# The MLP's down product by one level of Strassen's scheme, in a phase of its own

## The chip, the cores and the metric

One core of a Trainium2 chip. The metric is device microseconds of one execution, less is better. Four engines matter: TensorE (PE in the profile, its weight loads PEld), VectorE (DVE), ScalarE (ACT) and GpSimd (POOL); SyncE (SP) issues DMAs. Each runs its own stream of instructions in order and waits on semaphores. Matmuls add up in PSUM (8 banks of 128x512 fp32).

## The reference

One decoder layer on 1024 tokens of width 1024: two kinds of attention side by side, cross attention, an MLP, each added to the residual, and a last RMSNorm. The change touches only the MLP, and the end of the kernel behind it:

```python
def _sq_relu_mlp(h, w_up, w_down):        # w_up 1024 x 4096, w_down 4096 x 1024
    a = jax.nn.relu(h @ w_up)
    return (a * a) @ w_down
...
        x = x + _sq_relu_mlp(_rmsnorm(x, g_mlp), w_up, w_down)
    return _rmsnorm(x, g_final)
```

## The kernel before

Every fp32 operand of a product is split into a rounded part (hi, type fp32r) and the rest (lo). A product is three matmuls, hi*hi, hi*lo and lo*hi, in one bank (split_products, L527 to L529). ScalarE makes hi by a copy with rounding, VectorE makes lo = source - hi (lo_part, L1141).

The MLP goes through the 4096 hidden features in 8 groups of 512 (GROUPS). A group (mlp_group, one for each engine) has 8 up tiles and 16 down tiles:

- Up: tile j is 128 features by 512 tokens, 8 steps of the inner dimension, 24 matmuls, in bank psG[j % 2]. ScalarE applies Relu into r_ff, VectorE squares it, ScalarE rounds it into a_hi, VectorE makes a_lo.
- Down: for 8 token tiles and 2 halves of the output columns, 4 inner steps, 12 matmuls into psG[half]; VectorE adds each at once to the residual X, which lives in SBUF (L1477).

SP loads the weights of a group in 8 blocks of 512 KB into two raw buffers (raw_block); ScalarE (block_hi, L965) and VectorE (block_lo) split them into eight slots, placed between the tiles by hand. Group 0 is written out, as it also finishes the norm ahead of the MLP; TensorE runs the others in a loop. In the last group VectorE runs the final norm of a token tile behind its two adds: ScalarE sums squares (sq, L893) and takes the root, VectorE makes the variance, the reciprocal with one Newton step, and the scaled row f_hn (norm_scale, L1162), which SP stores. GpSimd does nothing in this kernel. The order on every engine is written out by hand; tile_done counts tiles finished by TensorE, tile_out tiles taken out of their bank, lo_done finished weight blocks.

Of the kernel before, what the change touches and what calls it, by code (L numbers as in the profile page):

```python
# [151 lines left out]
def hybrid_layer(nc, x, mem, g_mix, w_in, b_forget, w_out, g_xattn, g_mem, w_xq, w_xk, w_xv, w_xo,  # L152
# [8 lines left out]
    def k_rows(w):  # L161
# [3 lines left out]
        k_rows, (w_in, w_out, w_xq, w_xk, w_xv, w_xo, w_up))  # L165
    bias_rows = nc.dram_tensor("bias_rows", (2 * PAIRS, 8, T), f32).ap()
# [73 lines left out]
    r_ff = at("r_ff", [P, 2, HALF], f32, 130)  # L240
    a_hi = at("a_hi", [P, 4, T], f32r, 174)
    a_lo = at("a_lo", [P, 4, T], f32r, 190)

    f_hn = [at(f"f_hn{i}", [P, D], f32, 106 + 4 * i) for i in range(2)]
    f_gain = at("f_gain", [P, D], f32, 114)

    with ExitStack() as ctx:
# [65 lines left out]
        relu_out = sem("relu_out")  # L313
        sq_out = sem("sq_out")
        out_stored = [sem(f"out_stored{i}") for i in range(2)]
# [73 lines left out]
        def _(sp):  # L389
# [115 lines left out]
            with sp.Fori(0, GROUPS) as g:  # L505
                for i in range(8):
                    if i < 4:
                        raw_block(g * 8 + (C_MLP + i), i % 2, w_up_k[:, :, bass.ds(g * HALF + i * P, P)], cols)
                    else:
                        raw_block(g * 8 + (C_MLP + i), i % 2, w_down[bass.ds(g * HALF + (i - 4) * P, P), :], lambda r: r[:])  # L510

            sp.wait_ge(tile_done, G_MLP + (GROUPS - 1) * MLP_TILES + 8)
            gain(4, f_gain, g_final)
            for t in range(TT):
                sp.wait_ge(n_hn, N_F + t + 1)
                sp.dma_start(out_t[t], f_hn[t % 2][:]).then_inc(out_stored[t % 2], 16)
# [4 lines left out]
        @block.tensor
        def _(pe):
# [326 lines left out]
            def mlp_group(g):  # L849
                for j in range(8):  # L850
                    half, c = divmod(j, 4)
                    first = isinstance(g, int)
# [4 lines left out]
                    pe.wait_ge(tile_out, g * MLP_TILES + (G_MLP + j - 1))
                    tok = slice(half * HALF, (half + 1) * HALF)
                    split_products(psG[j % 2][:], [(*col_block(w_hi[MLP_SLOTS[c]], w_lo[MLP_SLOTS[c]], k), act_hi[:, k, tok], act_lo[:, k, tok])
# [3 lines left out]
                for t in range(TT):  # L863
                    for half in range(2):
                        j = 8 + 2 * t + half
                        cs = slice(half * HALF, (half + 1) * HALF)
                        if t == 0 and half == 0:
                            pe.wait_ge(lo_done, g * 8 + (B_BLOCKS + C_MLP + 8))

                        pe.wait_ge(tile_out, g * MLP_TILES + (G_MLP + j - 1))  # L870
                        tok = slice(t * P, (t + 1) * P)
                        split_products(psG[half][:], [(a_hi[:, c, tok], a_lo[:, c, tok], w_hi[MLP_SLOTS[4 + c]][:, cs], w_lo[MLP_SLOTS[4 + c]][:, cs])
                                                      for c in range(4)]).then_inc(tile_done, 1)

            mlp_group(0)
            with pe.Fori(1, GROUPS) as g:
                mlp_group(g)
# [3 lines left out]
        def _(act):  # L881
# [223 lines left out]
            def mlp_group(g, first, last):  # L1105
                for j in range(8):
                    half, c = divmod(j, 4)
                    act.wait_ge(tile_done, g * MLP_TILES + (G_MLP + j + 1))
# [9 lines left out]
                    if half == 0 and not first:  # L1118

                        block_hi(None, MLP_SLOTS[4 + c], g * 64 + 16 * raw_of(C_MLP + 4 + c)[1], c % 2)  # L1120
                    if half == 1 and not last and not first:

                        block_hi(None, MLP_SLOTS[c], g * 64 + 16 * raw_of(C_MLP + 8 + c)[1], c % 2)
                if first:
                    for c in range(4):
                        block_hi(C_MLP + 8 + c, MLP_SLOTS[c])

            mlp_group(0, True, False)
            with act.Fori(1, GROUPS - 1) as g:
                mlp_group(g, False, False)  # L1130
# [412 lines left out]
```

## Time and profile before

| | |
|---|---|
| Median of 3 runs | 1726.22 us (1726.02 to 1728.51) |
| Span of the profiled execution | 1724.9 us, granted clock 0.993 |
| Own time of the profiled execution | the page gives only its span |
| Busy: PE, DVE, ACT, POOL | 1672.5, 729.9, 586.3, 0.2 us |
| MLP with final norm | from about 1016 us to the end |

The page gives busy time of each engine, the span in 40 slices, the groups of instructions by line, and DMA issues with the time until they landed. A matmul's duration there is its latency: matmuls start closer together than they last. "Idle before" is the time an engine stood still ahead of an instruction, with what ended it.

### The profile page before, as it was taken

The page shows a single profiled execution, that of the slowest core. Times are in us where ns is not written, and L with a number is a line of the kernel's source. Part 1 is how long each engine was busy: PE and PEld are TensorE (multiplying, and loading weights), DVE is VectorE, ACT ScalarE, POOL GpSimd, SP SyncE. Part 2 cuts the span into 40 slices and gives each one's busy share as a digit, 9 for nine tenths or more (in the row PEclk, how much of TensorE's full clock was granted, in tenths as well). Part 3 has the DMA queues.
Part 4 walks back from the last instruction along what each step waited for, and adds up shares of the span by engine and source line. Part 5 has one row for each costly group of instructions (what it writes and reads, how often), then busy time and mean ns, then how long its engine had stood idle before and what let it go on. Part 6 is the DMA issues. An engine that isn't in the chain of part 4 may idle for free.

```text
span 1724.9 us, 22386 instructions
## 1 busy us (share of the span) xinstructions
PE 1672.5 (97%) x8592; PEld 1417.7 (82%) x8592; DVE 729.9 (42%) x1371; ACT 586.3 (34%) x1014; POOL 0.2 (0%) x4
## 2 busy tenths in 40 slices
PE   5999999999999799999999999999999999999997
PEld 4788888888888688898888888888888888888886
DVE  6444444444444544652343364342424242424235
ACT  5445545445455542430252242121313130303022
POOL 0000000000000000000000000000000000000000
PEclk9999999999999899999999999999999999999999
DMA  5001110011010331251102012120202020203012
GB/s 187 17 25 27 38 27 16 24 40 27 25 39 13 112 109 37 69 151 49 37 25 74 16 34 62 58 77 13 85 12 85 12 85 12 85 3 94 0 37 97
DMA packets 99972, 87.72 MB, mean 51 GB/s; under 512 B 3984, under 2 KB 87056, under 8 KB 99888
## 3 DMA queue, kind: packets, MB, share of 16 engines
q1 hardware_dynamic: 99904, 86.75, 16.3%
q8 instruction: 51, 0.84, 0.2%
q14 instruction: 17, 0.14, 0.0%
HBM read 82.41 MB, written 4.85 MB: 51 GB/s over the span
## 4 chain that ended last, share of the span: by engine, by line
PE 89%; DVE 4%; ACT 4%; issue 1%; DMA 1%; SPq 0%; DVEq 0%
PE psG L527 18%; PE psG L529 18%; PE psG L528 18%; PE psG L544 15%; PE psO L676 7%; PE psS L625 3%; PE psG L607 2%; PE psS L556 2%; PE psS L555 2%; PE psS L811 1%; PE psS L572 1%; ACT khh L930 1%; PE psG L831 1%; DVE act_lo L1141 1%; DVE w_lo L1141 1%
## 5 line engine op out<-in xcount | busy, mean ns | idle before, releaser
L527 PE MATMUL psG<-act_hi,w_hi 128*128 128x512 f32 x640 | 249.5, 390 | 0.0
L529 PE MATMUL psG<-act_hi,w_lo 128*128 128x512 f32 x640 | 249.0, 389 | 0.0
L528 PE MATMUL psG<-act_lo,w_hi 128*128 128x512 f32 x640 | 249.0, 389 | 0.0
L527 PE MATMUL psG<-w_hi,a_hi 128*128 128x512 f32 x512 | 200.1, 391 | 0.7
L528 PE MATMUL psG<-w_lo,a_hi 128*128 128x512 f32 x512 | 199.3, 389 | 0.0
L529 PE MATMUL psG<-w_hi,a_lo 128*128 128x512 f32 x512 | 199.2, 389 | 0.0
L1110 ACT ACTIVATE r_ff<-psG 128x512 f32<-128x512 f32 x64 | 38.3, 598 | 446.7 <-PE psG L529 446.7
L1141 DVE TENSOR_TENSOR w_lo<-raw,w_hi 128x1024 fp32r<-128x1024 f32 x126 | 154.0, 1224 | 64.7 <-ACT w_hi L965 41.4
L1477 DVE TENSOR_TENSOR X<-X,psG 128x512 f32<-128x512 f32 x128 | 87.9, 687 | 212.9 <-PE psG L529 212.9
L676 PEld LDWEIGHTS psO<-V,pT 128*128 128x128 f32 x1152 | 149.8, 195 | 18.5 <-ACT pT L978 6.4
L965 ACT ACTIVATE w_hi<-raw 128x1024 fp32r<-128x1024 f32 x104 | 108.7, 1049 | 140.2 <-PE psG L529 83.0
L544 PE MATMUL psG<-act_hi,w_hi 128*128 128x512 f32 x368 | 152.8, 415 | 3.5 <-DVE act_lo L1141 3.5
L544 PE MATMUL psG<-act_hi,w_lo 128*128 128x512 f32 x368 | 154.8, 421 | 0.0
L676 PE MATMUL psO<-V,pT 128*128 128x64 f32 x1152 | 146.2, 273 | 4.7 <-ACT pT L978 4.5
L544 PE MATMUL psG<-act_lo,w_hi 128*128 128x512 f32 x368 | 149.6, 406 | 0.0
L978 ACT ACTIVATE pT<-psS 128x1024 f32<-128x1024 f32 (+7 forms) x128 | 83.5, 652 | 187.7 <-PE psS L625 185.0
L529 PEld LDWEIGHTS psG<-act_hi,w_lo 128*128 128x128 f32 x640 | 120.1, 188 | 25.1
L527 PEld LDWEIGHTS psG<-act_hi,w_hi 128*128 128x128 f32 x640 | 120.1, 188 | 24.8
L528 PEld LDWEIGHTS psG<-act_lo,w_hi 128*128 128x128 f32 x640 | 120.1, 188 | 24.8
L1260 DVE CUSTOM_DVE_ANT_0 S<-psS,mask 128x1024 f32<-128x1024 f32 (+7 forms) x128 | 96.8, 756 | 70.0 <-PE psS L556 66.2
L952 ACT ACTIVATE S<-S,row_max 128x1024 f32<-128x1024 f32 (+7 forms) x128 | 99.1, 774 | 76.1 <-DVE row_max L1260 75.8
L527 PEld LDWEIGHTS psG<-w_hi,a_hi 128*128 128x128 f32 x512 | 96.1, 188 | 23.8 <-DVE a_lo L1141 4.1
(148 smaller groups left out, 2396.7 us busy)
## 6 DMA issues: line engine op xcount, KB each, us to landing
raw<-in_w_up_dram SPq DMA_DIRECT2D x32, 512.0 KB, 4.0
raw<-in_w_down_dram SPq DMA_DIRECT2D x32, 512.0 KB, 3.3
raw<-in_w_in_dram SPq DMA_DIRECT2D x22, 512.0 KB, 4.0
X<-in_x_dram SPq DMA_DIRECT2D x8, 512.0 KB, 8.2
raw<-in_w_out_dram SPq DMA_DIRECT2D x8, 512.0 KB, 3.9
raw<-in_w_xk_dram SPq DMA_DIRECT2D x8, 512.0 KB, 3.7
raw<-in_w_xv_dram SPq DMA_DIRECT2D x8, 512.0 KB, 3.7
raw<-in_w_xq_dram SPq DMA_DIRECT2D x8, 512.0 KB, 3.7
```

Source lines behind the costliest of these rows:

```text
L527: nc.tensor.matmul(dst, sh, mh, start=(k == 0), stop=False)
L528: nc.tensor.matmul(dst, sh, ml, start=False, stop=False)
L529: mm = nc.tensor.matmul(dst, sl, mh, start=False, stop=(k == n - 1))
L544: mm = nc.tensor.matmul(psG[j % 2][:], a, b, start=(r == 0), stop=(r == 23))
L625: mm = nc.tensor.transpose(psS[u % 2][:, b * P:(b + 1) * P], S_of(u)[:, b * P:(b + 1) * P], ident[:])
L676: mm = nc.tensor.matmul(psO[:, u % 2, 0:HEAD], pT[:, b * P:(b + 1) * P], V[par][:, b, h * HEAD:(h + 1) * HEAD], start=(b == 0), stop=(b == ...
L952: nc.scalar.activation(S_of(u), S_of(u), ACT.Exp, bias=row_max[:, u % 2:u % 2 + 1], scale=-1.0, accum_out=row_sum[:, u % 2:u % 2 + 1]).the ...
L965: nc.scalar.activation(w_hi[slot][:], raw[i][:], ACT.Copy).then_inc(hi_done, 1)
L978: nc.scalar.activation(pT[:, 0:n], psS[u % 2][:, 0:n], ACT.Copy).then_inc(pT_done, 1)
L1141: nc.vector.tensor_tensor(dst, src, hi.bitcast(f32), ALU.subtract).then_inc(sem_, 1)
L1260: nc.vector.tensor_tensor_reduce(out=S_of(u), in0=psS[u % 2][:, 0:n], in1=mask[:, T - n:T], scale=-1.0, scalar=3.0e38, op0=ALU.add, op1=AL ...
L1477: nc.vector.tensor_tensor(X[:, t, cs], X[:, t, cs], psG[half][:], ALU.add).then_inc(tile_out, 1)
```

## The change

The MLP becomes two phases. In the up phase all 8 groups run their 8 tiles; the squared activations go unrounded from r_ff (now four buffers) to a DRAM tensor a_rows, by DMAs of GpSimd. ScalarE only does the Relu, VectorE only squares. Weights of w_up alternate between two sets of four slots.

In the down phase the inner dimension is cut into 4 groups of 1024 (DOWN_GROUPS). In one group the activations (A, features by tokens) and w_down (B, features by output columns) are 2x2 matrices of 512x512 quarters, 1 MB each, loaded by SP from a_rows and w_down. Strassen's scheme in Winograd's form makes seven products (pos 0 to 6) in place of eight:

| pos | A operand | B operand | goes to |
|---|---|---|---|
| 0 | A11 | B11 | shared, and X(0,0) |
| 1 | A12 | B21 | X(0,0) |
| 2 | S1 = A21 + A22 | T1 = B12 - B11 | X(1,1), X(0,1) |
| 3 | S2 = S1 - A11 | T2 = B22 - T1 | added to shared |
| 4 | S4 = A12 - S2 | B22 | X(0,1); then shared is added to X(0,1) |
| 5 | S3 = A11 - A21 | T3 = B22 - B12 | added to shared; then shared to X(1,0), X(1,1) |
| 6 | A22 | T4 = T2 - B21 | subtracted from X(1,0) |

A product n (28 in all, N_PARTS) is 4 token tiles of 12 matmuls, into four banks (part_bank), odd and even n by turns. GpSimd makes the eight sums of a group, in place (SA, SB, A21, B12; semaphore sums_made). ScalarE rounds the operands of product n+1 (op_hi_out), VectorE makes their low parts (op_lo_out; op_done counts finished operand pairs) and all adds (part_add, share). The operands have two sets of buffers; those of n+1 may be written when product n-1 has ended. The final norm of token tiles 0 to 3 stands in VectorE's stream in product 26, that of tiles 4 to 7 in product 27. The down phase is written out, no engine loops in it.

The diff, cut to its core (added lines and the lines around them; the removed ones are those of mlp_group above):

```diff
+        return at(name, [P, 4, HALF], dt, kb)[:]
+    A11, B11, A12, B21 = (quarter_at(name, f32, kb) for name, kb in (("qA11", 198), ("qB11", 182), ("qA12", 190), ("qB21", 122)))
+    A21, A22 = act_f[0][:, 0:4, early], act_f[0][:, 4:8, early]
+    B12, B22 = act_f[1][:, 0:4, early], act_f[1][:, 4:8, early]
+    SA, SB = act_f[0][:, 4:8, late], act_f[1][:, 4:8, late]
+    opA = [(quarter_at("opA0_hi", f32r, 134), quarter_at("opA0_lo", f32r, 142)), (act_hi[:, 0:4, late], act_lo[:, 0:4, late])]
+    opB = [(quarter_at(f"opB{i}_hi", f32r, kb), quarter_at(f"opB{i}_lo", f32r, kb + 8)) for i, kb in enumerate((106, 150))]
...
+        DOWN = (((0, 0),), ((0, 0),), ((1, 1), (0, 1)), (), ((0, 1),), (), ((1, 0),))
+        DOWN_GROUPS = D_FF // T
+        N_PARTS = DOWN_GROUPS * len(DOWN)
+        def part_bank(n, s):
+            low = (psS[0][:, 0:HALF], psS[0][:, HALF:T], psS[1][:, 0:HALF], psS[1][:, HALF:T])
+            high = (psG[0][:], psG[1][:], psO[:, 0, :], psO[:, 1, :])
...
+            def quarter(src, g, ff, half):
+                rows = src[g * T + ff * HALF:g * T + (ff + 1) * HALF, half * HALF:(half + 1) * HALF]
+                return rows.rearrange("(k p) n -> p k n", p=P)
...
+            sp.wait_ge(tile_done, G_MLP + 16)
+            a_quarter("A11", A11, 0, 0, 0)
+            w_quarter("B11", B11, 0, 0, 0)
+            a_quarter("A12", A12, 0, 1, 0)
+            sp.wait_ge(lo_done, B_BLOCKS + C_MLP + 4 * GROUPS)
+            w_quarter("B21", B21, 0, 1, 0)
             gain(4, f_gain, g_final)
+            sp.wait_ge(tile_done, G_MLP + 8 * (GROUPS - 1) + 4)
+            a_quarter("A21", A21, 0, 0, 1)
+            a_quarter("A22", A22, 0, 1, 1)
+            w_quarter("B12", B12, 0, 0, 1)
+            w_quarter("B22", B22, 0, 1, 1)
+            for g in range(1, DOWN_GROUPS):
+                n, c = 7 * (g - 1), 8 * (g - 1)
+                sp.wait_ge(op_done, n + 1)
+                sp.wait_ge(sums_made, c + 2)
+                w_quarter("B11", B11, g, 0, 0)
+                sp.wait_ge(op_done, n + 2)
+                sp.wait_ge(sums_made, c + 6)
+                a_quarter("A12", A12, g, 1, 0)
+                w_quarter("B21", B21, g, 1, 0)
+                sp.wait_ge(sums_made, c + 7)
+                a_quarter("A11", A11, g, 0, 0)
+                sp.wait_ge(op_done, n + 5)
+                sp.wait_ge(sums_made, c + 8)
+                w_quarter("B22", B22, g, 1, 1)
+                sp.wait_ge(op_done, n + 6)
+                a_quarter("A21", A21, g, 0, 1)
+                w_quarter("B12", B12, g, 0, 1)
+                sp.wait_ge(op_done, n + 7)
+                a_quarter("A22", A22, g, 1, 1)
...
+        @block.gpsimd
+        def _(pool):
+            with pool.Fori(0, GROUPS) as g:
+                for j in range(8):
+                    half, c = divmod(j, 4)
+                    pool.wait_ge(sq_out, g * 8 + (j + 1))
+                    pool.dma_start(a_rows[bass.ds(g * HALF + c * P, P), half * HALF:(half + 1) * HALF],
+                                   r_ff[:, c, :]).then_inc(a_stored[c], 16)
+            def combine(dst, a, b):
+                nc.gpsimd.tensor_tensor(dst, a, b, ALU.subtract).then_inc(sums_made, 1)
+            for g in range(DOWN_GROUPS):
+                n, loaded = 7 * g, 16 * (g + 1)
+                if g:
+                    pool.wait_ge(op_done, n - 2)
+                else:
+                    pool.wait_ge(tile_done, G_MLP + 8 * GROUPS)
+                pool.wait_ge(quarter_loaded["A21"], loaded)
+                pool.wait_ge(quarter_loaded["A22"], loaded)
+                nc.gpsimd.tensor_tensor(SA, A21, A22, ALU.add).then_inc(sums_made, 1)
+                if g:
+                    pool.wait_ge(op_done, n)
+                pool.wait_ge(quarter_loaded["B11"], loaded)
+                pool.wait_ge(quarter_loaded["B12"], loaded)
+                combine(SB, B12, B11)
+                pool.wait_ge(op_done, n + 3)
+                pool.wait_ge(quarter_loaded["A11"], loaded)
+                combine(SA, SA, A11)
+                pool.wait_ge(quarter_loaded["B22"], loaded)
+                combine(SB, B22, SB)
+                pool.wait_ge(op_done, n + 4)
+                combine(SA, A12, SA)
+                combine(SB, SB, B21)
+                combine(A21, A11, A21)
+                combine(B12, B22, B12)
         @block.tensor
@@ -846,35 +965,47 @@
             residual_product(G_XO, C_XO, XO_SLOTS, N_X, x_hn, (0, 1), lambda half, t: None)
...
+            def up_group(g, par, first=False):
                 for j in range(8):
                     half, c = divmod(j, 4)
+                    slot = MLP_SLOTS[4 * par + c]
                     if half == 0:
+                        pe.wait_ge(lo_done, g * 4 + (B_BLOCKS + C_MLP + c + 1))
                     if first and c == 0:
                         pe.wait_ge(n_lo, N_X + (half + 1) * TT // 2)
+                    if first and j < 2:
+                        pe.wait_ge(tile_out, G_MLP + j - 1)
+                    else:
...
+            def down_part(n):
+                a_op, b_op = opA[n % 2], opB[n % 2]
+                pe.wait_ge(op_done, n + 1)
+                for s in range(4):
+                    if n >= 2:
+                        pe.wait_ge(part_out, 4 * (n - 2) + s + 1)
+                    elif n == 1 and s < 2:
+                        pe.wait_ge(up_out, 8 * GROUPS)
+                    tok = slice(s * P, (s + 1) * P)
+                    for k in range(4):
+                        for r, (a, b) in enumerate(((0, 0), (0, 1), (1, 0))):
+                            mm = nc.tensor.matmul(part_bank(n, s), a_op[a][:, k, tok], b_op[b][:, k, :],
+                                                  start=(k == 0 and r == 0), stop=(k == 3 and r == 2))
+                    mm.then_inc(part_done, 1)
+            for n in range(N_PARTS):
+                down_part(n)
...
+            def op_hi_out(n):
+                g, pos = divmod(n, 7)
+                loaded, sums = 16 * (g + 1), 8 * g
+                a, b = ((A11, B11), (A12, B21), (SA, SB), (SA, SB), (SA, B22), (A21, B12), (A22, SB))[pos]
+                a_made = ((quarter_loaded["A11"], loaded), (quarter_loaded["A12"], loaded), (sums_made, sums + 1), (sums_made, sums + 3),
+                          (sums_made, sums + 5), (sums_made, sums + 7), (quarter_loaded["A22"], loaded))[pos]
+                b_made = ((quarter_loaded["B11"], loaded), (quarter_loaded["B21"], loaded), (sums_made, sums + 2), (sums_made, sums + 4),
+                          (quarter_loaded["B22"], loaded), (sums_made, sums + 8), (sums_made, sums + 6))[pos]
+                if n >= 2:
+                    act.wait_ge(part_done, 4 * (n - 1))
+                else:
+                    act.wait_ge(tile_done, G_MLP + 8 * (GROUPS - 1 + n))
+                act.wait_ge(*a_made)
+                nc.scalar.activation(opA[n % 2][0], a, ACT.Copy).then_inc(op_hi, 1)
+                act.wait_ge(*b_made)
+                nc.scalar.activation(opB[n % 2][0], b, ACT.Copy).then_inc(op_hi, 1)
...
+            def up_group(g, par, first=False, last=False):
                 for j in range(8):
                     half, c = divmod(j, 4)
...
+            for n in range(N_PARTS):
+                if n + 1 < N_PARTS:
+                    op_hi_out(n + 1)
+                if n % 7 == 0:
+                    g = n // 7
+                    for s in range(4):
+                        act.wait_ge(part_done, 4 * n + s + 1)
+                        if g:
+                            act.wait_ge(shared_added, shared_out(g - 1, 1, 1, s))
+                        else:
+                            act.wait_ge(a_stored[s], 16 * 2 * GROUPS)
+                        nc.scalar.activation(shared[:, s, :], part_bank(n, s), ACT.Copy).then_inc(shared_set, 1)
...
+            def op_lo_out(n, side):
+                hi, lo = (opA, opB)[side][n % 2]
+                pos = n % 7
+                src = ((A11, A12, SA, SA, SA, A21, A22), (B11, B21, SB, SB, B22, B12, SB))[side][pos]
+                dve.wait_ge(op_hi, 2 * n + side + 1)
+                e = nc.vector.tensor_tensor(lo, src, hi.bitcast(f32), ALU.subtract)
+                if side:
+                    e.then_inc(op_done, 1)
+            def share(i, j, s):
+                nc.vector.tensor_tensor(x_part(i, j, s), x_part(i, j, s), shared[:, s, :], ALU.add).then_inc(shared_added, 1)
+            def part_add(n, s):
+                pos = n % 7
+                dve.wait_ge(part_done, 4 * n + s + 1)
+                g = n // 7
+                if pos == 0:
+                    dve.wait_ge(shared_set, 4 * g + s + 1)
+                if pos == 3:
+                    dve.wait_ge(part_out, 4 * (n - 3) + s + 1)
+                if pos == 5:
+                    dve.wait_ge(shared_added, shared_out(g, 0, 1, s))
+                if pos in (3, 5):
+                    e = nc.vector.tensor_tensor(shared[:, s, :], shared[:, s, :], part_bank(n, s), ALU.add)
+                for i, j in DOWN[pos]:
+                    if pos == 2 and g:
+                        dve.wait_ge(shared_added, shared_out(g - 1, i, j, s))
+                    if pos == 6:
+                        dve.wait_ge(shared_added, shared_out(g, i, j, s))
+                    before = max([m for m in range(n) if (i, j) in DOWN[m % 7]], default=None)
+                    if before is not None:
+                        dve.wait_ge(part_out, 4 * before + s + 1)
+                    src = shared[:, s, :] if pos == 0 else part_bank(n, s)
+                    e = nc.vector.tensor_tensor(x_part(i, j, s), x_part(i, j, s), src, ALU.subtract if pos == 6 else ALU.add)
+                e.then_inc(part_out, 1)
+                if pos in (4, 5):
+                    dve.wait_ge(part_out, 4 * n + s + 1)
+                    for i, j in (((0, 1),), ((1, 0), (1, 1)))[pos - 4]:
+                        share(i, j, s)
...
+            def up_group(g, par, first=False, last=False):
                 for j in range(8):
                     half, c = divmod(j, 4)
...
+            for n in range(N_PARTS):
+                if n + 1 < N_PARTS:
+                    op_lo_out(n + 1, 0)
+                part_add(n, 0)
+                if n + 1 < N_PARTS:
+                    op_lo_out(n + 1, 1)
+                for s in range(1, 4):
+                    if n == N_PARTS - 2:
+                        final_var(s - 1)
+                    part_add(n, s)
+                    if n == N_PARTS - 2:
+                        final_scale(s - 1)
+                    if n == N_PARTS - 1:
+                        final_var(3 + s)
+                        final_scale(3 + s)
+                if n == N_PARTS - 2:
+                    final_var(3)
+                    final_scale(3)
+            final_var(TT - 1)
             final_scale(TT - 1)
```

## Rows read from the trace of the kernel before

**Rows 1.** Page, part 1: engine, busy us, share, instructions.

```profile
PE 1672.5 (97%) x8592; PEld 1417.7 (82%) x8592; DVE 729.9 (42%) x1371; ACT 586.3 (34%) x1014; POOL 0.2 (0%) x4
```

**Rows 2.** Page, part 2: busy tenths and TensorE's granted clock in 40 slices.

```profile
PE   5999999999999799999999999999999999999997
...
PEclk9999999999999899999999999999999999999999
```

**Rows 3.** Grouped lines, 1016 us on, PE: count | busy us, mean ns | idle before.

```profile
L527 PE MATMUL psG<-w_hi,a_hi 128*128 128x512 f32 x512 | 200.1, 391 | 0.7
L528 PE MATMUL psG<-w_lo,a_hi 128*128 128x512 f32 x512 | 199.3, 389 | 0.0
L529 PE MATMUL psG<-w_hi,a_lo 128*128 128x512 f32 x512 | 199.2, 389 | 0.0
```

**Rows 4.** Timeline of group 0's down tiles: start us, us, engine.

```profile
1065.62 0.69 DVE L1477 TENSOR_TENSOR X<-X,psG 128x512 f32<-128x512 f32 x1 [2.41 <-PE psG L529]
...
1103.69 0.69 DVE L1477 TENSOR_TENSOR X<-X,psG 128x512 f32<-128x512 f32 x1 [2.03 <-PE psG L529]
```

**Rows 5.** Timeline, VectorE's squares: first and last of group 1, first of group 2.

```profile
1109.85 0.69 DVE L1461 TENSOR_TENSOR r_ff<-r_ff 128x512 f32<-128x512 f32 x1 [5.46 <-ACT r_ff L1110]
...
1147.85 0.69 DVE L1461 TENSOR_TENSOR r_ff<-r_ff 128x512 f32<-128x512 f32 x1 [1.88 <-ACT r_ff L1110]
1197.26 0.69 DVE L1461 TENSOR_TENSOR r_ff<-r_ff 128x512 f32<-128x512 f32 x1 [5.46 <-ACT r_ff L1110]
```

**Rows 6.** Waits: engine line <- releaser: us in total, times, longest.

```profile
PEld psG L527 <- DVE a_lo L1141: 4.1, 8, 0.5
```

**Rows 7.** Grouped lines, 1016 us on, ACT.

```profile
L965 ACT ACTIVATE w_hi<-raw 128x1024 fp32r<-128x1024 f32 x60 | 62.6, 1044 | 17.7 <-DMA raw<-in_w_up_dram 17.7
L1112 ACT ACTIVATE a_hi<-r_ff 128x512 fp32r<-128x512 f32 x64 | 40.5, 633 | 51.2 <-DVE r_ff L1461 51.2
L1110 ACT ACTIVATE r_ff<-psG 128x512 f32<-128x512 f32 x64 | 38.3, 598 | 446.7 <-PE psG L529 446.7
```

**Rows 8.** Windows: us, busy PE PEld DVE ACT POOL, clock, DMA share, GB/s.

```profile
1106.00:1150.00 44.00, 43.91 (x195) 36.05 (x193) 19.66 (x23) 17.29 (x24) 0.00 (x0) 1.00 0.28 84
...
10.00:20.00 10.00, 5.59 (x25) 4.40 (x24) 8.77 (x21) 7.21 (x13) 0.00 (x0) 1.00 1.11 352
```

**Rows 9.** DMA issues, 500 us on: count, KB each, us to landing.

```profile
raw<-in_w_down_dram SPq DMA_DIRECT2D x32, 512.0 KB, 3.3
...
out_dram<-f_hn SPq DMA_DIRECT2D x8, 512.0 KB, 2.6
```

**Rows 10.** Grouped lines, 1016 us on, DVE.

```profile
L1477 DVE TENSOR_TENSOR X<-X,psG 128x512 f32<-128x512 f32 x128 | 87.9, 687 | 212.9 <-PE psG L529 212.9
L1141 DVE TENSOR_TENSOR w_lo<-raw,w_hi 128x1024 fp32r<-128x1024 f32 x60 | 73.5, 1225 | 14.3 <-ACT w_hi L965 14.3
...
L1141 DVE TENSOR_TENSOR a_lo<-r_ff,a_hi 128x512 fp32r<-128x512 f32 x64 | 44.3, 692 | 44.8 <-ACT a_hi L1112 44.8
```

**Rows 11.** Grouped lines, POOL: one of four.

```profile
L1530 POOL MEMSET const-float32-1.0<- 128x1 f32 x1 | 0.1, 98 | 0.0
```

**Rows 12.** Timeline of the end: a final norm, the last matmul, last row, last store.

```profile
1712.16 0.15 DVE L1146 TENSOR_SCALAR var<-sum_sq 128x1 f32<-128x1 f32 x1 [1.22 <-ACT psO L893]
...
1713.07 1.28 DVE L1162 SCALAR_TENSOR_TENSOR f_hn<-X,rstd,f_gain 128x1024 f32<-128x1024 f32 x1
...
1715.27 0.39 PE L529 MATMUL psG<-w_hi,a_lo 128*128 128x512 f32 x1
1715.69 0.69 DVE L1477 TENSOR_TENSOR X<-X,psG 128x512 f32<-128x512 f32 x1 [0.74 <-PE psG L529]
1716.41 1.03 ACT L893 ACTIVATE psO<-X 128x1024 f32<-128x1024 f32 x1 [3.87 <-DVE X L1477]
...
1720.54 1.28 DVE L1162 SCALAR_TENSOR_TENSOR f_hn<-X,rstd,f_gain 128x1024 f32<-128x1024 f32 x1
1721.85 0.33 SPq L516 DMA_DIRECT2D out_dram<-f_hn  x1
```

More of the change, by code:

```diff
@@ L238, in hybrid_layer, with quarter_at @@
     pTx = [at(f"pTx{i}", [P, 2 * X_HEADS, 2 * P], f32, 190 + 8 * i) for i in range(2)]
[L240 to L245, printed above, removed]
+    r_ff = at("r_ff", [P, 4, HALF], f32, 174)
+    act_f = [at(f"act_f{i}", [P, KT, T], f32, 32 * i) for i in range(2)]
+    early, late = slice(0, HALF), slice(HALF, T)
+    def quarter_at(name, dt, kb):
+        return at(name, [P, 4, HALF], dt, kb)[:]
[5 more added lines that the diff above has]
+    opB = [(quarter_at(f"opB{i}_hi", f32r, kb), quarter_at(f"opB{i}_lo", f32r, kb + 8)) for i, kb in enumerate((106, 150))]
+    f_hn = [at(f"f_hn{i}", [P, D], f32, 98 + 4 * i) for i in range(2)]
+    f_gain = at("f_gain", [P, D], f32, 130)
+    f_sq = at("f_sq", [P, D], f32, 166)
+    shared = quarter_at("shared", f32, 174)
     with ExitStack() as ctx:
@@ L312, in hybrid_layer @@
         hi_out = sem("hi_out")
[L313 removed]
+        up_out = sem("up_out")
         sq_out = sem("sq_out")
+        a_stored = [sem(f"a_stored{c}") for c in range(4)]
+        quarter_loaded = {name: sem(f"{name}_loaded") for name in ("A11", "A12", "A21", "A22", "B11", "B12", "B21", "B22")}
+        sums_made = sem("sums_made")
+        op_hi = sem("op_hi")
+        op_done = sem("op_done")
+        part_done = sem("part_done")
+        part_out = sem("part_out")
+        shared_set = sem("shared_set")
+        shared_added = sem("shared_added")
         out_stored = [sem(f"out_stored{i}") for i in range(2)]
@@ L505, in _ @@
             with sp.Fori(0, GROUPS) as g:
[L506 to L512, printed above, removed]
-            gain(4, f_gain, g_final)
+                for i in range(4):
+                    raw_block(g * 4 + (C_MLP + i), i % 2, w_up_k[:, :, bass.ds(g * HALF + i * P, P)], cols)
@@ L862, in mlp_group @@
                         last_norm_trs(N_X, x_hn)
[L863 to L877, printed above, removed]
+            up_group(0, 0, True)
+            with pe.Fori(0, GROUPS // 2 - 1) as it:
+                up_group(it * 2 + 1, 1)
+                up_group(it * 2 + 2, 0)
+            up_group(GROUPS - 1, 1)
+            def down_part(n):
[14 more added lines that the diff above has]
+                down_part(n)
         @block.scalar
@@ L1117, in mlp_group @@
                         block_hi(C_MLP + 2 + j, MLP_SLOTS[2 + j])
[L1118 to L1130, printed above, removed]
-            mlp_group(GROUPS - 1, False, True)
-            for t in range(TT):
-                n = N_F + t
-                sq(n, X[:, t, :], (tile_out, G_MLP + (GROUPS - 1) * MLP_TILES + 8 + 2 * t + 2))
-                root(n)
+                    if not first and not last and j % 2 == 0:
+                        m = j // 2
+                        block_hi(None, MLP_SLOTS[4 * (1 - par) + m], g * 32 + 16 * raw_of(C_MLP + 4 + m)[1], m % 2)
+                    if last and j == 4:
+                        op_hi_out(0)
+            up_group(0, 0, True)
+            with act.Fori(0, GROUPS // 2 - 1) as it:
+                up_group(it * 2 + 1, 1)
+                up_group(it * 2 + 2, 0)
+            up_group(GROUPS - 1, 1, last=True)
+            for n in range(N_PARTS):
[10 more added lines that the diff above has]
+                        nc.scalar.activation(shared[:, s, :], part_bank(n, s), ACT.Copy).then_inc(shared_set, 1)
+            for t in range(TT):
+                i, s = divmod(t, 4)
+                waits = [(shared_added, shared_out(DOWN_GROUPS - 1, i, 1, s))]
+                if i:
+                    waits.append((part_out, 4 * (N_PARTS - 1) + s + 1))
+                sq(N_F + t, X[:, t, :], *waits, squares=f_sq[:])
+                root(N_F + t)
         @block.vector
```

74 lines of the change are left out of this document (34 added, 40 removed).

## The prediction

> **What bounds the kernel now.** I first read the busy shares: TensorE 97% of the span, VectorE 42%, ScalarE 34%, GpSimd four tiny instructions [rows 1]. TensorE's row in the slices is 9 nearly everywhere from the second slice on, with the granted clock at 8 or 9 tenths or more [rows 2]. So only what changes TensorE's count of matmuls, or makes it wait, can move the time, until the last matmul; after it a tail of other engines sets the end. The grouped lines of the MLP stretch (1016 us to the end) show the products that the change replaces: 3 x 512 matmuls of 128x512 for the down product, with 0.7 us idle in all [rows 3]. Their mean of 390 ns is a latency, since they overlap. The pace is read from VectorE's adds, one for every 12 matmuls: 15 of them, of which first and last stand in [rows 4], lie 38.07 us apart over 14 gaps, 2.719 us each, or 0.2266 us for a matmul. The up product goes at the same pace: seven tiles of 24 matmuls in 38.00 us, 5.43 us each [rows 5]. A whole group takes 1197.26 - 1109.85 = 87.41 us [rows 5], where its 384 matmuls are worth 87.0. The 0.4 us left is the wait for a_lo between up and down, 8 times 0.5 us, which the waits name [rows 6].
>
> **Removed: matmuls.** The down product has 8 groups x 16 tiles x 12 = 1536 matmuls. After: 4 groups x 7 products x 4 tiles x 12 = 1344. 192 fewer x 0.2266 = -43.5 us. The up product keeps 1536, each with the same operand shapes, so I leave its pace.
>
> **Removed: the waits between up and down**, 8 x 0.4 = -3 us. Up tiles now need only the Relu to leave their bank (0.6 us of ScalarE [rows 7], a tile lasts 5.4 us). At the one turn that is left, product 0 has operands made during the last up group, when ScalarE and VectorE have room (they are busy for 17.3 and 19.7 of 44 us in such a stretch [rows 8]), and banks of its own. Product 1 is prepared under product 0. Nothing is late.
>
> **Added in the up phase:** 64 stores of 256 KB from GpSimd's queue, one per 5.4 us, 48 GB/s; a buffer is written again only 4 tiles (21.8 us) later. Stores of the result, 512 KB by SP's queue, land in 2.6 us [rows 9]; GpSimd's queue has no row. Even at 10 us each it is covered, and below nothing it can't be. Cost 0. Weight blocks: half as many as before, one per 10.9 us against ScalarE 1.04 us and VectorE 1.23 us [rows 7, 10]. Cost 0.
>
> **Added in the down phase: loads.** Eight quarters of 1 MB in one group of seven products, 76 us, or 110 GB/s. The chip moved 352 GB/s in one early stretch [rows 8]; the load of 512 KB lands in 3.3 us [rows 9]. I take 3 to 6 us for 1 MB. The latest of them, A22 of the next group, is asked for in product 5 and needed by GpSimd only for product 2 of the next group, two products later; SP's queue holds nothing else. Cost 0, up to 5 us for a late quarter, kept for the range.
>
> **Added: operands and sums per product.** A product is 48 matmuls, 10.88 us. In it:
> - ScalarE rounds A and B of the next product: 128x2048 each. From 633 ns at 512 and 1044 ns at 1024 columns [rows 7] a step of 512 is 411 ns, so 1.87 us, 3.7 a product. Four more 128x512 copies (2.4 us) in product 0. Room enough.
> - VectorE makes the low parts: 692 ns at 512, 1225 at 1024 [rows 10], step 533, so 2.29 us each, 4.6 a product. Adds of 128x512 at 0.69 [rows 10]: per token tile 1, 1, 2, 1, 2, 3, 1 in products 0 to 6, 11 in all, 44 a group, 30.4 us. With 14 low parts (32.1) it is 62.5 of 76.2 us, 82%. Product 5 alone asks for 4.6 + 8.3 = 12.9 us, above 10.88, but product 6 (7.4) gives it back, and banks are due only two products later. Covered, but hardly.
> - GpSimd makes eight sums of 128x2048 per group. No row shows it on a tensor, only memsets of 0.1 us on one column [rows 11]. Bounds for one sum, p: from below one VectorE pass, 2.29 us; from above two such passes, as if each operand took a pass of its own, 4.58 us. (The Trainium skill, GPSIMD Engine Reference, section 3.1, gives 4497 ns for an fp32 add of 2048 elements and 2293 ns for VectorE; the second agrees with 2.29 from [rows 10], the first no run here shows. With it the chain below is 0.5 us shorter.) I take the upper one, 4.58: ScalarE's pass of one operand (1.87) and VectorE's of two (2.29) differ by a fifth only, so rows set no price for an engine of another kind, and the safe side decides.
>
> **The chain that can make TensorE wait** goes through GpSimd in place. S2 and T2 overwrite the sums of product 2, so they start when the low parts of product 2 are made; S4, T4, S3, T3 start when the low parts of product 3 are made; product 5 needs T3, the last. Start: ScalarE begins product 2's operands when product 0 ends, i.e. as product 1 starts; 1.87 + 2.29 for A, an add, 2.29 for B: 7.2 us into product 1, so 3.7 us before product 2. The end is due three products later, 32.6 us. Allowed: 36.3 us. If VectorE and GpSimd don't touch each other: 2p, then rounding and low part of product 3's B (4.2), 4p, then the same for product 5's B (4.2): 6p + 8.3 = 35.8 us. No stall, at p = 4.58, with 0.5 us to spare, and from there 6 us per group for each us of p. That is a knife's edge: p = 5.5 would cost 5 us a group, 20 in all.
>
> If VectorE's passes with two SBUF operands and GpSimd's sums shut each other out wholly, all six low parts of products 3, 4, 5 stand in the chain, ScalarE's roundings beside the sums: 6p + 6 x 2.29 = 41.2 us, with 2.6 us of adds between A's and B's low part, 43.8; and T1 delays its start by 1.9 us, so that 34.4 are allowed. Stall 9.4 us a group, 38 in all. No row shows the two engines side by side on SBUF, so 0 and 38 are the ends. I take the middle, 19 us: some of the low parts fall between sums, others are held.
>
> **The tail.** Before, the last matmul ends at 1715.66, and the span 9.2 us later, after add, squares, root, two normalised tiles and a store [rows 12]. After, product 26 has 4.6 us of low parts, 12 adds (8.2) and four norms on VectorE at 2.2 each (from var at 1712.16 to the end of f_hn at 1714.35 [rows 12]), 21.6 us against 10.9, begun 1.4 late; it ends 1.2 us after the last matmul of product 27. Then 4 adds (2.8), four norms (8.8), one sum of squares that is not hidden (1.2) and the store with what follows (from 1721.82 to 1724.9, 3.1): 17.1, with waits between about 17.7. That is +8.5 us. Bounds: +4 if squares and norms slip into gaps, +11 if a store's landing holds f_hn.
>
> **Sum.** Against the span of 1724.9: -43.5 - 3.0 + 8.5 = 1686.9 without a stall; + 19 = 1705.9. The span is 1.3 us under the median of the runs shown (1726.22), so 1707.2; I forecast 1708.
>
> **Rivals.**
> - No hindrance between VectorE and GpSimd, p at or below 4.58: 1686.9 + 1.3 = 1688. For it: low parts and sums take different tiles, and GpSimd idles for half the group. Against: the chain fits with only 0.5 us to spare.
> - Full exclusion: 1686.9 + 38 + 1.3 = 1726, no change, within 1719 to 1733 by 0.1 us of latency here and there (it counts 24 times). Speaking for it: VectorE works 82% of the down phase, so there is hardly a sum without a low part that wants in. (By the Trainium skill, SBUF - State Buffer, "Who interferes with whom", a VectorE instruction with two SBUF inputs and a GpSimd instruction that reads SBUF block each other wholly, whichever starts first; no run here shows it so far. It would give this 1726.)
> - Slower: exclusion, and GpSimd runs S4, T4, S3, T3 without letting VectorE in, all operands of product 4 behind them. Chain: 6p = 27.5, product 3's low parts with adds 6, product 4's 5.3, product 5's with the adds left over 8 = 46.9 us, stall 12.5 a group, 50 in all: 1738, and 1750 to 1770 where p is 5 to 5.5. It decides from the point where the stall passes (43.5 + 3 - 8.5) / 4 = 9.5 us a group.
> - That the change doesn't do what it says (TensorE at another pace in the unrolled down phase): nothing in the rows speaks for it; the first group of the MLP is written out as well, and it is the one whose pace [rows 4] show. No chance of its own.
>
> **Numbers.** Partial hindrance 0.35 (1700 to 1719), none 0.20 (1688), full exclusion 0.29 (half of it above 1729.7, a quarter below 1722.8), GpSimd ahead 0.16. A difference of 0.2%, 3.4 us, is about what a measurement can tell. Faster: 0.35 + 0.20 + 0.08 = 0.63; same 0.07; slower 0.14 + 0.16 = 0.30. Range: 1686 to 1745; partial hindrance alone 1700 to 1719.
>
> **What would show it.** TensorE: 1344 down matmuls at 0.227 us apart. Waits of TensorE's weight load on low parts of products 3, 4 and 5 and nowhere else; GpSimd's sum near 4.6 us; low parts longer than 2.3 us, or late behind a sum, if the engines hinder each other. A tail of 17 to 18 us. I am wrong if TensorE waits for a quarter's load, for a bank, or at the turn from up to down, or if a GpSimd sum is far from 4.6 us.

## The result: slower by 2.2%, and the profile after

The changed kernel takes 1764.16 us (median of 4 runs, 1763.64 to 1764.91), the kernel before 1727.2 us beside it: ratio 1.0219, 95% interval 1.0204 to 1.0233. The forecast was 1708 us and faster, with a range up to 1745. The profiled execution has a span of 1762.7 us, 37.8 above the one of before.

The page of the changed kernel, parts 1 and 2, the rows that answer to [rows 1] and [rows 2]:

```profile
PE 1648.6 (94%) x8400; PEld 1395.1 (79%) x8400; DVE 872.0 (49%) x1379; ACT 628.4 (36%) x990; POOL 204.2 (12%) x100
...
PE   5999999999999899999999999999999888888886
...
POOL 0000000000000000000000000100000543535270
PEclk9999999999999999999999999999999999898988
```

192 matmuls are gone, as planned. But in the last quarter, the down phase, TensorE falls from 9 to 8 tenths, GpSimd is at work, and the granted clock sinks. Up to 1366 us next to nothing is lost. From the start of the first down matmul (1366.10) to that of the last (1744.76) pass 378.7 us, where the 1343 steps between them at 0.2266 are worth 304.3: 74.3 us too many. Eleven gaps between matmuls, each counted from start to start less one step, make 52.8 us of it. Counted by products of the phase: 6.1 us ahead of product 1, 6.0 ahead of 4, 5.8 ahead of 7, then 0.8 ahead of 10, 6.9 ahead of 11, 5.8 ahead of 14, and so on. The waits of TensorE name VectorE's low parts (engine line <- releaser: us, times, longest; the rows of PE and of its weight loads tell of the same gaps), where [rows 6] had 4.1 us:

```profile
PEld psG L1003 <- DVE opB_lo L1619: 34.0, 6, 7.2
PE psG L1003 <- DVE opB_lo L1619: 31.5, 6, 6.8
PEld psS L1003 <- DVE opB_lo L1619: 21.7, 5, 7.2
PE psS L1003 <- DVE opB_lo L1619: 19.6, 5, 6.8
```

VectorE is not simply overloaded. The same size of instruction takes from 2.28 to 11.49 us. Timeline of the changed kernel at the turn to the down phase and in products 3 and 4, VectorE's low parts and GpSimd's sums (start us, us):

```profile
1368.73 11.49 DVE L1619 TENSOR_TENSOR act_lo<-qA,act_hi 128x2048 fp32r<-128x2048 f32 x1 [1.11 <-ACT act_hi L1249]
1368.90 4.63 POOL L622 TENSOR_TENSOR act_f<-act_f 128x2048 f32<-128x2048 f32 x1
1373.47 4.59 POOL L612 TENSOR_TENSOR act_f<-act_f,qB 128x2048 f32<-128x2048 f32 x1
1380.75 2.28 DVE L1619 TENSOR_TENSOR opB_lo<-qB,opB_hi 128x2048 fp32r<-128x2048 f32 x1
...
1410.62 4.64 POOL L612 TENSOR_TENSOR act_f<-act_f,qB 128x2048 f32<-128x2048 f32 x1
1412.72 4.70 DVE L1619 TENSOR_TENSOR opA_lo<-act_f,opA_hi 128x2048 fp32r<-128x2048 f32 x1 [3.16 <-ACT opA_hi L1249]
1415.22 6.58 POOL L612 TENSOR_TENSOR act_f<-qA,act_f 128x2048 f32<-128x2048 f32 x1
1417.94 6.01 DVE L1619 TENSOR_TENSOR opB_lo<-act_f,opB_hi 128x2048 fp32r<-128x2048 f32 x1
1421.76 6.60 POOL L612 TENSOR_TENSOR act_f<-act_f 128x2048 f32<-128x2048 f32 x1
```

Read it by ends. T4 ends at 1415.26. The low part issued at 1412.72 ends at 1417.42, 2.2 us behind it: it did nothing until T4 was over. S3, which runs 4.6 us when alone, takes 6.58 us, because that low part was in first. The next low part ends at 1423.95, 2.2 us behind S3. So a wait lies inside the recorded duration, and the idle column shows none of it. The first pair is worse: the low part that begins at 1368.73 ends at 1380.22, behind both sums. (SBUF - State Buffer, "Who interferes with whom", of the Trainium skill, says that such a pair blocks each other wholly; by that rule, the trace agrees. It adds that the order of issue decides who waits. The record doesn't bear that out here: the second sum, issued at 1373.47, went ahead of the low part issued at 1368.73.)

What follows a gap is the second loss. Timeline of the changed kernel, TensorE around product 4:

```profile
1417.80 0.39 PE L1003 MATMUL psO<-opB_hi,act_lo 128*128 128x512 f32 x1
1424.00 0.80 PE L1003 MATMUL psS<-opB_hi,opA_hi 128*128 128x512 f32 x1 [5.81 <-DVE opB_lo L1619]
1424.59 0.63 PE L1003 MATMUL psS<-opB_lo,opA_hi 128*128 128x512 f32 x1
1425.02 0.63 PE L1003 MATMUL psS<-opB_hi,opA_lo 128*128 128x512 f32 x1
...
1428.79 0.39 PE L1003 MATMUL psS<-opB_hi,opA_lo 128*128 128x512 f32 x1
1429.02 0.40 PE L1003 MATMUL psS<-opB_hi,opA_hi 128*128 128x512 f32 x1
```

and windows of the same kernel (columns as in [rows 8]):

```profile
1424.00:1426.00 2.00, 2.00 (x5) 1.63 (x6) 2.00 (x4) 0.00 (x0) 2.00 (x1) 0.50 1.04 404
1426.00:1428.00 2.00, 2.00 (x6) 1.54 (x5) 2.00 (x1) 0.00 (x0) 2.00 (x1) 0.50 0.14 54
1430.00:1432.00 2.00, 2.00 (x10) 1.65 (x9) 1.97 (x4) 0.32 (x1) 0.00 (x0) 1.00 0.89 335
```

The granted clock is 0.50, the level of 1.2 GHz. Starts are 0.427 us apart in place of 0.227, and 11 matmuls take 4.79 us, 2.3 us too many. "Busy" reads 2.00 of 2.00 all the while. Eight of the gaps are of 5.8 us or more and have this behind them, 11 to 14 slow matmuls and 2.3 to 2.9 us each time.

### The profile page after: what moved, and what is told of

It is laid out like the page before. It is cut to its first block, busy times and chain, and to the rows that moved or that the text cites. A ratio compares the mean times of both kernels' runs of the same rounds, so it can differ in the third digit from the quotient of the medians.

```text
span 1762.7 us, 22051 instructions
## 1 busy us (share of the span) xinstructions
PE 1648.6 (94%) x8400; PEld 1395.1 (79%) x8400; DVE 872.0 (49%) x1379; ACT 628.4 (36%) x990; POOL 204.2 (12%) x100
## 4 chain that ended last, share of the span: by engine, by line
PE 73%; DVE 11%; issue 6%; ACT 5%; DMA 2%; POOL 2%; POOLq 0%; SPq 0%; DVEq 0%; ACTq 0%
PE psG L663 14%; PE psG L646 11%; PE psG L648 11%; PE psG L647 11%; PE psO L795 7%; DVE opB_lo L1619 4%; PE psS L744 3%; PE psS L1003 3%; PE psG L726 2%; PE psG L1003 2%; PE psS L675 2%; POOL act_f L612 2%; PE psS L674 2%; PE psO L1003 2%; PE psS L930 1%
## 5 line engine op out<-in xcount | busy, mean ns | idle before, releaser
L607 POOL DMA_DIRECT2D a_rows<-r_ff x64 | 34.7, 542 | 1333.5 <-DVE r_ff L1658 1333.5
L1658 DVE TENSOR_TENSOR r_ff<-r_ff 128x512 f32<-128x512 f32 x64 | 44.3, 693 | 247.7 <-ACT r_ff L1259 247.7
L1299 DVE TENSOR_TENSOR w_lo<-raw,w_hi 128x1024 fp32r<-128x1024 f32 x94 | 114.9, 1224 | 63.1 <-ACT w_hi L1096 39.7
L1096 ACT ACTIVATE w_hi<-raw 128x1024 fp32r<-128x1024 f32 x72 | 75.6, 1054 | 124.3 <-PE psG L648 79.8
L1003 PE MATMUL psS<-opB_hi,opA_hi 128*128 128x512 f32 x224 | 91.2, 407 | 19.6 <-DVE opB_lo L1619 19.6
L1449 DVE TENSOR_SCALAR X<-psO,row_inv 128x64 f32 (+1 forms) x128 | 36.4, 284 | 112.0 <-PE psO L795 103.4
L744 PE MATMUL psS<-ident,S 128*128 128x128 f32 x576 | 86.0, 276 | 4.8 <-ACT S L1083 4.7
```

The costliest lines, as they stand in the source:

```text
L744: mm = nc.tensor.transpose(psS[u % 2][:, b * P:(b + 1) * P], S_of(u)[:, b * P:(b + 1) * P], ident[:])
L1003: mm = nc.tensor.matmul(part_bank(n, s), a_op[a][:, k, tok], b_op[b][:, k, :], start=(k == 0 and r == 0), stop=(k == 3 and r == 2))
L1096: nc.scalar.activation(w_hi[slot][:], raw[i][:], ACT.Copy).then_inc(hi_done, 1)
L1299: nc.vector.tensor_tensor(dst, src, hi.bitcast(f32), ALU.subtract).then_inc(sem_, 1)
```

## The experiments

**e1_tiny_sums.** The full sums are left out.

```diff
-                nc.gpsimd.tensor_tensor(dst, a, b, ALU.subtract).then_inc(sums_made, 1)
+                nc.gpsimd.tensor_tensor(dst[:, 0, 0:8], a[:, 0, 0:8], b[:, 0, 0:8], ALU.subtract).then_inc(sums_made, 1)
```

> The changed kernel, but GpSimd's eight sums of a group are made on 8 columns of one row block only (the full sums are left out; SA and SB are filled once by a load); every wait and every other instruction stays. Theory P (all of TensorE's waiting in the down phase comes from GpSimd's sums, by their length and by the port they share with VectorE): no wait over 0.5 us is left, the clock stays at its upper level, the tail stays near 17.6 us, so 1724.9 - 43.5 - 3.0 + 8.4 + 1.3 = 1688 us. Rival L (VectorE's own load of 82%, or late loads, make TensorE wait): the waits at products 4, 7, 11 and so on stay for the larger part, over 1735 us.

Measured: 1691.24 us, ratio 0.9788 (0.9768 to 0.9808), span 1689.1. There is no gap over 0.5 us in the down phase, and all 54 low parts after the turn take the same time. Grouped lines of this kernel, with a row of its GpSimd:

```profile
L1623 DVE TENSOR_TENSOR opB_lo<-act_f,opB_hi 128x2048 fp32r<-128x2048 f32 x20 | 45.7, 2284 | 0.0
...
L616 POOL TENSOR_TENSOR act_f<-qA,act_f 128x8 f32<-128x8 f32 x8 | 1.6, 203 | 42.5 <-DVE opB_lo L1623 42.5
```

In the changed kernel the same group has a mean of 3026. Theory P stands: VectorE's own load, the loads and the banks cost nothing. This kernel also measures what the change is worth without its stalls. From the first matmul of the MLP to the last pass 654.5 us (1016.67 to 1671.14), before 701.1 (1014.18 to 1715.27, [rows 12]): 46.6 us less. The tail is 17.6 us. The MLP itself begins 2.5 us later than before, and 1.9 us later in the changed kernel, in a stretch that the change leaves alone; why is open.

**e2_lo_psum.** The low parts are not computed; the instructions that stand for them read one operand from PSUM.

```diff
-                e = nc.vector.tensor_tensor(lo, src, hi.bitcast(f32), ALU.subtract)
+                other = part_bank(n, 0).rearrange("p (o n) -> p o n", o=1).to_broadcast([P, 4, HALF])
+                e = nc.vector.tensor_tensor(lo, src, other, ALU.is_gt)
```

> The changed kernel, but VectorE's 56 low parts of 128x2048 take their second operand from a PSUM bank (one bank read four times) in place of the rounded operand in SBUF, as a comparison in place of the subtraction (so the low parts are not computed). Size, order and waits stay, and GpSimd's sums are whole. Theory P1 (VectorE with two SBUF operands and GpSimd shut each other out): low parts last 2.3 us throughout, GpSimd's sums 4.6 us, not 6.6, TensorE's waits shrink to at most 1 us each, 1690 to 1697 us. Rival P2 (the chain through six sums of 4.6 us is too long by itself, the port adds little): waits of 4 us or more at products 4, 11, 18, 25 stay, above 1725 us.

Measured: 1699.98 us, ratio 0.9839 (0.9819 to 0.9858), a little above the range, and one wait is longer than Theory P1 allows. Grouped lines:

```profile
L612 POOL TENSOR_TENSOR act_f<-act_f,qB 128x2048 f32<-128x2048 f32 x8 | 37.1, 4632 | 0.0
...
L1620 DVE TENSOR_TENSOR opA_lo<-act_f,psS 128x2048 fp32r<-128x2048 f32 x10 | 22.9, 2286 | 17.0 <-ACT opA_hi L1249 17.0
```

Whole sums beside low parts of the same size, and both keep their lone durations; the gaps at products 4 and 7 are gone, three of 0.5 us ahead of products 11, 18 and 25 are left. So it is the second SBUF operand of VectorE, not the length of the chain. One gap of 3.9 us stays, ahead of product 1, and it has the same cause: the add of `shared` into X has two SBUF operands too, and waits for two sums. The matmuls behind this gap are slow too, 1.7 us more, and the tail is 19.1 us in place of 17.6.

```profile
1369.87 4.63 POOL L622 TENSOR_TENSOR act_f<-act_f 128x2048 f32<-128x2048 f32 x1
1371.36 0.59 ACT L1286 ACTIVATE shared<-psS 128x512 f32<-128x512 f32 x1
1372.05 7.55 DVE L1648 TENSOR_TENSOR X<-X,shared 128x512 f32<-128x512 f32 x1
...
1374.45 4.59 POOL L612 TENSOR_TENSOR act_f<-act_f,qB 128x2048 f32<-128x2048 f32 x1
```

Here the second sum was issued 2.4 us after the add and still went ahead of it.

**e3_dve_sums.** GpSimd's sums go into VectorE's stream, behind the low part that frees their place.

```diff
                 if n + 1 < N_PARTS:
                     op_lo_out(n + 1, 1)
+                    sums((n + 1) // 7, (n + 1) % 7)
```

> The changed kernel with the eight sums of a group made by VectorE (2.28 us each) in its own order, right behind the low part that frees their place; GpSimd only stores in the up phase. VectorE's load in the down phase becomes 62.5 + 18.3 = 80.8 us a group against 76.2 of TensorE. Theory P: VectorE alone bounds the phase, 4.6 us a group, and the bunch of four sums (9.1 us) makes one wait of a few us: 20 to 35 us in all with the slower clock behind it, 1708 to 1725 us, so less than the 1764 with GpSimd's help. Rival L (VectorE's load is what costs): slower than 1764.

Measured: 1717.48 us, ratio 0.994 (0.992 to 0.996). That is inside Theory P's range. Four gaps of 4.6 to 5.1 us ahead of products 4, 11, 18 and 25, 19.2 us, as the bunch of four sums stands ahead of the adds and the next low parts, and 7.9 us of slow matmuls behind them. More work on the busier engine, and 47 us less than with a helper.

**e4_stall.** e1 with an idle wait put in; the full sums are left out as there.

```diff
+                if pos == 4:
+                    act.wait_ge(gain_loaded[4], 16)
+                    for i in range(9):
+                        act.wait_ge(idled, 9 * (n // 7) + i)
+                        nc.scalar.activation(f_sq[:], f_gain[:], ACT.Copy).then_inc(idled, 1)
```

> e1_tiny_sums with a pure wait put in: ScalarE makes nine idle copies of 128x1024 (1.1 us each, 9.8 us) ahead of the operands of product 4 in each of the four groups. In e1 those operands are ready 3.9 us early, so TensorE waits 5.9 us, four times, 24 us; no port is shared and no sum is large. Theory C (a wait of that length brings TensorE's clock to its lower level, and the matmuls behind it run at 0.43 in place of 0.227 us, 2.4 us more a wait, as behind the waits of the changed kernel): e1 + 33, 1724 us. Rival N (the slow matmuls are due to something else, such as loads or the port): e1 + 24, 1715 us, no matmul above 0.24 us apart behind the wait.

Measured: 1725.36 us, span 1722.6, that is e1 + 33.5. Timeline of its TensorE at product 4:

```profile
1409.76 0.39 PE L1008 MATMUL psO<-opB_hi,act_lo 128*128 128x512 f32 x1
1416.09 0.79 PE L1008 MATMUL psS<-opB_hi,opA_hi 128*128 128x512 f32 x1 [5.95 <-DVE opB_lo L1629]
1416.68 0.63 PE L1008 MATMUL psS<-opB_lo,opA_hi 128*128 128x512 f32 x1
```

The four gaps are 6.1 us each, 24.4; the other 9.1 us, 1.6 to 2.8 a gap, are the slow matmuls behind them (granted clock 0.50 from 1416 to 1418), with next to nothing on GpSimd and every low part at 2.3 us. Theory C stands.

**e7_sums_in_four.** Each sum in four instructions.

```diff
+                for k in range(4):
+                    e = nc.gpsimd.tensor_tensor(dst[:, k, :], a[:, k, :], b[:, k, :], op)
+                e.then_inc(sums_made, 1)
```

> The changed kernel, each GpSimd sum of 128x2048 in four instructions of 128x512 (semaphore behind the last). Work on both engines is the same. Theory W (what hurts is that a VectorE low part waits for a whole sum that is not even needed next): a low part waits 1.2 us in place of up to 4.6, the waits at products 4 halve, 1735 to 1745 us. Rival T (only the total of work that is shut out counts, the chain stays 6 sums and 6 low parts): 1764 us within 5.

Measured: 1752.32 us, ratio 1.0144 (1.0124 to 1.0164). Between the two: 12 us better than the changed kernel, but above W's range. In products 3 and 4 a low part now waits little, and the sums pay for it, as this timeline shows:

```profile
1414.13 9.14 POOL L613 TENSOR_TENSOR act_f<-act_f,qB 128x512 f32<-128x512 f32 x4
...
1416.21 2.61 DVE L1621 TENSOR_TENSOR opA_lo<-act_f,opA_hi 128x2048 fp32r<-128x2048 f32 x1 [3.58 <-ACT opA_hi L1251]
```

At the turn the low part of product 1 still waits for two whole sums, all eight pieces:

```profile
1369.82 12.32 DVE L1621 TENSOR_TENSOR act_lo<-qA,act_hi 128x2048 fp32r<-128x2048 f32 x1 [1.11 <-ACT act_hi L1251]
```

```profile
1369.99 5.04 POOL L613 TENSOR_TENSOR act_f<-act_f 128x512 f32<-128x512 f32 x4
1374.98 5.00 POOL L613 TENSOR_TENSOR act_f<-act_f,qB 128x512 f32<-128x512 f32 x4
```

The gaps sum to 45.7 us in place of 52.8, in other places: those at products 7, 14 and 21 are gone, those at 4, 11, 18 and 25 shrink to 0.4 to 2.1 us, and new ones of 5.2 to 6.9 us stand ahead of products 5, 12, 19 and 26, which need T3, the last sum. Smaller pieces move the wait from one engine to the other; the shut-out work stays.

**e5_weight_sums_early** and **e6_no_gpsimd_down.** The sums of weights don't depend on activations, so GpSimd can make them in the up phase, where VectorE is busy for 72.6 of 304 us (changed kernel, 1060 to 1364). From e5, with the five buffers for B operands in turn:

```diff
+            def b_operand(n):
+                g, pos = divmod(n, 7)
+                t = {2: 0, 3: 1, 5: 2, 6: 3}.get(pos)
+                if t is None:
+                    src = quarter(w_down, g, *{0: (0, 0), 1: (1, 0), 4: (1, 1)}[pos])
+                else:
+                    src = t_rows[(4 * g + t) * HALF:(4 * g + t + 1) * HALF, :].rearrange("(k p) n -> p k n", p=P)
+                sp.dma_start(B_ring[n % 5], src).then_inc(ring_loaded[n % 5], 16)
```

> The changed kernel with the four weight sums of each group (T1 to T4) made by GpSimd in the up phase, where VectorE is idle three quarters of the time, stored to DRAM and loaded as operands into a ring of five buffers; GpSimd makes four sums a group in the down phase in place of eight. Theory P with the chain as the measure: the chain of products 2 to 5 loses three sums (T2, T4, T3), 13.8 us of the 43.8, and stays below 34: no wait over 1 us, 1688 to 1692 us, faster than both kernels. Rival H (each sum beside VectorE costs its share whatever its place): half of the 53 us of waits and half of the clock's loss stay, about 1727 us.

Measured: 1702.16 us, ratio 0.9852 (0.9836 to 0.9869). Seven gaps of 0.7 to 1.8 us are left, 10.3 in all. They have the old cause. The gaps at products 1, 7 and 21 stand behind S1; the low part that product 11 waits for stands behind S3 of that group (GpSimd's and VectorE's timeline).

```profile
1482.44 4.62 POOL L687 TENSOR_TENSOR act_f<-qA,act_f 128x2048 f32<-128x2048 f32 x1
```

```profile
1484.53 4.68 DVE L1668 TENSOR_TENSOR act_lo<-act_f,act_hi 128x2048 fp32r<-128x2048 f32 x1 [3.16 <-ACT act_hi L1298]
```

Neither expectation fits: the longest gap is 1.8 us, where Theory P allowed 1, so the chain measure was nearly right, but 1688 to 1692 was missed by 10 us.

> e5_weight_sums_early with the four activation sums of a group made by VectorE too, so that GpSimd does nothing in the down phase. VectorE: 62.5 + 4 x 2.28 = 71.6 us a group against 76.2 of TensorE. Theory P: e5's seven waits (10.3 us) come from low parts that stand behind GpSimd's sums; without them at most 1 us of waiting a group: 1691 to 1695 us. Rival L (VectorE at 94% is late in bunches): 1702 us or more.

Measured: 1691.17 us, ratio 0.9789 (0.9773 to 0.9805), 36.9 us faster than the kernel before and 73 faster than the change. No gap over 0.5 us in the down phase. Its windows line for that phase:

```profile
1366.00:1673.00 307.00, 306.71 (x1354) 253.62 (x1352) 271.65 (x267) 114.65 (x83) 0.54 (x1) 1.00 0.38 129
```

VectorE is busy for 271.65 of 307 us, 88%, and TensorE doesn't wait for it. In the up phase GpSimd's 16 sums take 4614 ns on average, their lone time, but they did meet VectorE's work, and it was VectorE that waited. Its squares have two SBUF operands too; grouped lines of the up phase (1016 to 1366), and one square in the timeline:

```profile
L1691 DVE TENSOR_TENSOR r_ff<-r_ff 128x512 f32<-128x512 f32 x63 | 73.5, 1167 | 200.3 <-ACT r_ff L1292 200.3
```

```profile
1161.83 4.60 POOL L624 TENSOR_TENSOR u<-u,u 128x2048 f32<-128x2048 f32 x1 [9.06 <-DMA u<-in_w_down_dram]
```

```profile
1162.02 4.96 DVE L1691 TENSOR_TENSOR r_ff<-r_ff 128x512 f32<-128x512 f32 x1 [3.18 <-ACT r_ff L1292]
```

In the changed kernel every square takes 0.69 us. Here 12 squares take up to 5.4 us, and three low parts of weights 6.2 to 6.5 us in place of 1.2, though each was issued 0.5 to 0.8 us ahead of the sum that it waited for; together VectorE stands shut out for some 45 us. TensorE has no gap from it: VectorE is recorded busy for 117 of 304 us there in place of 72.6, these waits included. So the exclusion is the same in both phases, and what differs is the room around it. This version beats both kernels.

## Why the prediction was wrong

Step by step, against the span:

| Term | Predicted | Measured | From |
|---|---|---|---|
| fewer matmuls, waits of the turn | -43.5 - 3.0 | -46.6 | first MLP matmul to last, e1 against before |
| later start of the MLP | none | 1.9 | changed kernel against before |
| one GpSimd sum | 4.58 us, bounds 2.29 and 4.58 | 4.6 alone | changed kernel, e2 |
| tail behind the last matmul | 9.2 + 8.5 | 17.6 | changed kernel, e1 |
| TensorE waits in the down phase | 19 (0 to 38) | 52.8 | changed kernel |
| slower matmuls behind the waits | none | 21.4 | first MLP matmul to last, 728.7 against e1's 654.5, less the waits |

With 8.4 for the tail (17.6 less the 9.2 of before): -46.6 + 1.9 + 8.4 + 52.8 + 21.4 = 37.9, the measured 37.8.

**The step that failed** is "I take the middle, 19 us", the term for all of TensorE's waiting. It cost 52.8 us in gaps and 21.4 in slow matmuls, 55.2 more than the term, in three ways.

First, the middle itself, 10.3 us. VectorE's passes with two SBUF operands and GpSimd's sums exclude each other wholly. With no row on it, I averaged two ends. On the chain that I had followed, products 3 and 4 of the four groups lost 29.3 us, where the full-exclusion chain said 38 and the middle 19. So the middle was as near as the end that had the right mechanism, and the error here is the smallest of the three.

Second, the exclusion was followed through one chain only, products 2 to 5. S1 and T1 lie outside it, and I had only noted that T1 shifts the chain's start by 1.9 us. They fell on the low parts of product 1 at the turn and of products 7, 14 and 21: 6.1 + 3 x 5.8 = 23.5 us, for which the sum had nothing. I had written "Nothing is late" of this turn; product 1's low part took 11.49 us. S1 waits for the load of A22, which lands just as the low parts of the next group's first product are due: in the second group S1 starts at 1451.47 and product 7's low part at 1451.50, and that takes 6.72 us.

Third, a wait of TensorE was priced at its length. Eight waits of 5.8 us or more cost 2.3 to 2.9 us each again in slow matmuls, 20.7 of the 21.4 us. With these two measured terms the rival of full exclusion comes out at 1726 + 24 + 21 = 1771 us, slower and not "no change". The rival "Slower" names 1750 to 1770, which holds the measured 1764, but for sums of 5 to 5.5 us; with the measured 4.6 it says 1738, so that band hits by luck. And the chances gave full exclusion, centred on 1726, half its weight above 1729.7, which nothing in its sum supports.

**What was right.** The 46.5 us for the matmuls and for the old waits between up and down (46.6 measured): that TensorE's count is what the change buys; that the loads, the stores by GpSimd's queue, the banks and VectorE's 82% cost nothing (e1); GpSimd's sum at the upper bound; the tail, from VectorE's backlog; the edge of no stall without exclusion (e2 keeps three gaps of 0.5 us there). The rival that GpSimd keeps its turn is half borne out: at the turn its second sum passed a waiting VectorE instruction (changed kernel, e2; in e7 all eight pieces passed it), in products 3 and 4 the engines went by turns, and in the up phase of e6 three low parts lost against a sum that was issued after them. What decides it I can't tell.

## What to carry to other kernels

Two engines that shut each other out are one engine for the instructions that do it: add up their times for the stretch, every such instruction and not just those of one chain, before moving work to the idle one. Here eight sums a group, 36.8 us on the helper, cost 74 us in all; on VectorE itself, 18.3 us a group, they cost 27 us in all. The four weight sums a group cost TensorE nothing in the up phase, though VectorE stood still for them there too, since it had the room. And price a wait of TensorE with what comes behind it: up to 1.8 us it cost its length and 0.1 us more, from 3.9 us on 1.5 to 3.0 us more, and between 2.0 and 2.5 us (e7) 1.6 us more in three cases of five.

## What the runs showed of the hardware

- A VectorE pass of 128x2048 with both operands in SBUF takes 2.28 us alone and up to 11.49 behind two sums of GpSimd (12.32 in e7); with one operand in PSUM it takes 2.28 in every case (e2). GpSimd's sum: 4.6 us alone, 6.6 with one such pass in its way. The wait is recorded as busy time of the instruction, so the idle columns miss it: compare the durations of one form.
- A GpSimd sum of 128x512 lasts about 1.27 us, and one of 128x8 0.20 us, so mostly size and not a fixed cost sets the 4.6.
- In the up phase a square of 128x512 on VectorE, 0.69 us alone, took up to 5.4 us behind one GpSimd sum (e6).
- Behind a gap of 6.1 us the granted clock was 0.50, the level of 1.2 GHz, and matmuls of 128x512 started 0.427 us apart. Behind the gaps of 5.8 to 6.9 us in the changed kernel that lasted 4.8 to 6.1 us, behind the four equal gaps of e4 3.1 to 5.7 us; so one length of gap has no one price. Behind gaps of 0.8 us in the changed kernel and of up to 1.8 us in e5 they started 0.23 us apart.
